# RWKV scan of a diffusion layer: inverse by four-quarter products and a TensorE transpose, and later slots for some operand jobs

## The edit

The four blocks that a chunk and direction have for `Z` and `T` are laid out so that the head picks the partition half and the diagonal block lies along the free axis. With that each product reads one half of the partitions and writes either half, and consecutive matmuls use all four 64x64 quarters of the array instead of two. The products Z x T and VectorE's addition to `T` are gone: `T` is now a TensorE transpose of `TD` (two 128x128 per chunk and round), put in PSUM beside Z and copied by ScalarE after Z. GpSimd no longer starts `T`; it copies the finished diagonal blocks into `TT` ahead of the chain, which VectorE did before. The front jobs are placed anew: the last operand products of direction 1 and the bonus go from the rounds into the chain, the first transposes (KT0, BT0) into rounds 5 and 6. The two fills (bf16 matmuls whose results nobody reads) between the steps of round 6 are gone, and the fills of the chain are arranged differently. The next tile's pair products wait for the keys (`s_kb`) instead of the whole front.

```diff
-    (J_DEC0, J_DEC1, J_NORM, J_RATE0, J_RATE1, J_VT, J_ST, J_SCAN1, J_SUB1, J_KEYS1, J_NONE0, J_NONE1, J_NONE2, J_BONUS) = range(14)
+    (J_DEC0, J_DEC1, J_RATE0, J_RATE1, J_NORM, J_VT, J_ST, J_OPA0, J_OPB0, J_SCAN1, J_SUB1, J_KEYS1, J_OPA1, J_OPB1,
+     J_KT0, J_BT0, J_KT1, J_BT1, J_BONUS) = range(19)
+    BEFORE_TURNS, TURNS = range(J_KT0), (J_KT0, J_BT0, J_KT1, J_BT1, J_BONUS)
+    NO_JOB = None
+    SLOTS = ((J_DEC0, J_DEC1, J_RATE0), (J_RATE1, J_NORM, J_VT), (J_ST, J_OPA0, NO_JOB), (J_OPB0, J_SCAN1, NO_JOB),
+             (J_SUB1, J_KT0, J_KEYS1), (NO_JOB, J_BT0, NO_JOB))
+    CHAIN_AT = {CT: (J_OPA1, J_OPB1), 1: (J_KT1,), 2: (J_BT1,), 3: (J_BONUS,)}
...
+        pair = lambda b: F[b][:, :].rearrange("p (k n) -> p k n", k=2)
+        products = lambda b: pair(b)[:, :, 0:(GROUPS[b][1] - GROUPS[b][0]) * P]
+        turned_T = lambda b: pair(b)[:, :, 2 * P:2 * P + (GROUPS[b][1] - GROUPS[b][0]) * P]
...
-                def t_start(b):
-
-                    for p in range(*GROUPS[b]):
-                        g_.tensor_tensor(T[:, p, :, :].rearrange("p (e h) n -> p e h n", e=2), Mq[:, ORDER[p], 0:2, :, :],
-                                         levels[:, 0, :, :].unsqueeze(2).broadcast_to([P, 2, 2, HD]), ALU.mult)
-                    g_.drain()
-                    flat = wide_of(T, b).rearrange("p c q n -> p (c q) n")
-                    g_.tensor_tensor(flat, flat, eye[:, :].unsqueeze(1).broadcast_to([P, (GROUPS[b][1] - GROUPS[b][0]) * NPROB, HD]), ALU.add).then_inc(s_ti, 1)
-
...
+                for b in range(NGR):
+                    g_.wait_ge(s_tt, i * ND + ND - NGR + b + 1)
+                    for hs in HALVES:
+                        g_.drain()
+                        ins = g_.tensor_copy(TT[hs, CHUNKS[b], :, hs], wide_of(TD, b)[hs])
+                    ins.then_inc(s_diag, 1)
...
-                for at, dr, which in ((J_VT, 0, (0, 1)), (J_ST, 0, (2,)), (J_KEYS1, 1, (0, 1)), (J_NONE1, 1, (2,))):
...
                 for rd in range(TOP):
-                    nq = NPROB if rd < TOP - 1 else 2
                     def evict(b):
                         act.wait_ge(s_z, i * NS + NGR * rd + b + 1)
-                        act.activation(wide_of(Z, b)[:, :, 0:nq, :], ps_of(b_z(b), b, nq), ACT.Copy).then_inc(s_zs, 1)
+                        if rd < TOP - 1:
+                            dst = flat_of(Z, b).rearrange("p c (x n) -> p x c n", x=2)
+                            act.activation(dst, products(b).rearrange("p x (c n) -> p x c n", n=P), ACT.Copy)
+                        else:
+                            dst = wide_of(Z, b)[:, :, 0::2, :].rearrange("p c x n -> p x c n")
+                            src = products(b).rearrange("p x (c n) -> p x c n", n=P)[:, :, :, 0:HD]
+                            act.activation(dst, src, ACT.Copy)
+                        dst = flat_of(T, b).rearrange("p c (e n) -> p e c n", e=2)
+                        act.activation(dst, turned_T(b).rearrange("p e (c n) -> p e c n", n=P), ACT.Copy).then_inc(s_t, 1)
...
-                        if not last and PER_ROUND * rd + b < NSLOT:
-                            front(PER_ROUND * rd + b, i + 1, 1 - m)
+                        if not last:
+                            front(SLOTS[rd][b], i + 1, 1 - m)
                         if rd == TOP - 1:
                             act.wait_ge(s_dtt, i * NS + NGR * rd + b + 1)
                             for dr, hs in enumerate(HALVES):
-                                ins = act.activation(TT[hs, CHUNKS[b], 2 * dr:2 * dr + 2, HALVES[1 - dr]], ps_of(b_z(b), b, 2)[hs], ACT.Copy)
+                                src = products(b)[hs].rearrange("p h (c n) -> p c h n", n=P)[:, :, :, 0:HD]
+                                ins = act.activation(TT[hs, CHUNKS[b], 2 * dr:2 * dr + 2, HALVES[1 - dr]], src, ACT.Copy)
-                if not last:
-                    front(J_KT0, i + 1, 1 - m)
-                    if not last and n in TURN_AT:
-                        front(TURN_AT[n], i + 1, 1 - m)
+                    if not last:
+                        for job in CHAIN_AT.get(n, ()):
+                            front(job, i + 1, 1 - m)
...
-                    if l < TOP:
-                        for q in range(NPROB):
-                            for hs in HALVES:
-                                last = pe.matmul(ps_of(b_z(b), b)[hs, c, q, :], Mo[hs, p, q, :], TD[hs, p, q, :], start=True, stop=True)
-                    else:
-                        g = ORDER[p]
-                        for h in range(2):
-                            for dr, hs in enumerate(HALVES):
-                                os_ = HALVES[1 - dr]
-                                last = pe.matmul(ps_of(b_z(b), b, 2)[hs, c, h, :], Mq[os_, g, 2, h, :], TT[os_, g, 2 * dr + h, os_], start=True, stop=True)
+                    for dr in range(2):
+                        o = slice(c * P + dr * HD, c * P + (dr + 1) * HD)
+                        if l < TOP:
+                            for h, hs in enumerate(HALVES):
+                                for x, xs in enumerate(HALVES):
+                                    last = pe.matmul(products(b)[hs, x, o], Mo[xs, p, 2 * dr + h, :], TD[xs, p, 2 * dr + h, :],
+                                                     start=True, stop=True)
+                        else:
+                            x, xs = 1 - dr, HALVES[1 - dr]
+                            for h, hs in enumerate(HALVES):
+                                last = pe.matmul(products(b)[hs, x, c * P:c * P + HD], Mq[xs, ORDER[p], 2, h, :],
+                                                 TD[xs, p, 2 * dr + h, :], start=True, stop=True)
+                for c, p in enumerate(range(*GROUPS[b])):
+                    for dr in range(2):
+                        last = pe.transpose(turned_T(b)[:, dr, c * P:(c + 1) * P], TD[:, p, 2 * dr:2 * dr + 2, :].rearrange("p h n -> p (h n)"), ident[:, :])
                 last.then_inc(s_z, 1)
 
             def t_step(i, n):
                 b, l = steps[n]
-                pe.wait_ge(s_zs, i * NS + n + 1)
-                if l == 1:
-                    pe.wait_ge(s_ti, i * NGR + b + 1)
-                else:
-                    pe.wait_ge(s_t, i * ND + n - NGR + 1)
+                pe.wait_ge(s_t, i * NS + n + 1)
                 pe.sem_inc(s_pe_turn, 1)
                 for c, p in enumerate(range(*GROUPS[b])):
-                    if l == TOP:
-                        for h in range(2):
-                            for dr, hs in enumerate(HALVES):
-                                last = pe.matmul(ps_of(b_z(b), b, 2)[hs, c, h, :], T[hs, p, 2 * dr + h, :], Z[hs, p, h, :], start=True, stop=True)
-                    else:
-                        for q in range(NPROB):
-                            for hs in HALVES:
-                                last = pe.matmul(ps_of(b_z(b), b)[hs, c, q, :], T[hs, p, q, :], Z[hs, p, q, :], start=True, stop=True)
+                    for dr in range(2):
+                        o = slice(c * P + dr * HD, c * P + (dr + 1) * HD)
+                        if l < TOP:
+                            for x, xs in enumerate(HALVES):
+                                for h, hs in enumerate(HALVES):
+                                    last = pe.matmul(products(b)[xs, h, o], T[hs, p, 2 * dr + x, :], Z[hs, p, 2 * x + dr, :], start=True, stop=True)
+                        else:
+                            x, xs = dr, HALVES[dr]
+                            for h, hs in enumerate(HALVES):
+                                last = pe.matmul(products(b)[xs, h, c * P:c * P + HD], T[hs, p, 2 * dr + x, :], Z[hs, p, 2 * (1 - dr), :],
+                                                 start=True, stop=True)
                 last.then_inc(s_dtt, 1)
...
-            def turn(n, i, m, last):
-
-                if not last:
-                    front(n, i + 1, 1 - m)
-                elif n != J_KT0:
-                    fill(3)
+            def chain_jobs(n, i, m, last):
+
+                for job in CHAIN_AT.get(n, ()):
+                    if not last:
+                        front(job, i + 1, 1 - m)
+                    else:
+                        fill(3)
...
-                pe.wait_ge(s_front, i + 1)
+                pe.wait_ge(s_kb, 2 * i + 2)
...
-                    if rd == TOP - 1:
-                        turn(J_KT0, i, m, last)
                     for b in range(NGR):
                         if b == 1:
                             z_step(i, NGR * rd + 2)
-                        if not last and PER_ROUND * rd + b < NSLOT:
-                            front(PER_ROUND * rd + b, i + 1, 1 - m)
-                        if rd == TOP - 1 and b:
-                            fill(2)
+                        if not last:
+                            front(SLOTS[rd][b], i + 1, 1 - m)
                         t_step(i, NGR * rd + b)
+                pe.wait_ge(s_full, i * NGR + 1)
                 fill(3)
                 pe.wait_ge(s_full, i * NGR + NGR)
```

(83 more changed lines are left out.)

6 lines of the change are left out of this document (removed).

## The computation

```python
def wkv7_scan(r, w, k, v, kk, a, s0, reverse):
    def step(S, inp):
        r_t, w_t, k_t, v_t, kk_t, a_t = inp
        sa = jnp.einsum('bhij,bhj->bhi', S, -kk_t)
        S = (S * w_t[:, :, None, :] + sa[..., None] * (kk_t * a_t)[:, :, None, :]
             + v_t[..., None] * k_t[:, :, None, :])
        y = jnp.einsum('bhij,bhj->bhi', S, r_t)
        return S, y
```

## The kernel as it stood

| | |
|---|---|
| time of the kernel, median of 3 (lowest, highest) | 2625.44 us (2624.58, 2629.59) |
| span of the profiled execution | 2623.2 us |
| TensorE busy in it | 2420.0 us (92%) |
| VectorE, ScalarE, GpSimd busy in it | 1013.8, 636.3, 358.7 us |
| stretch of the scan read below (one tile: pair products from 689.46 us, next rounds from 706.17 us) | within 420 to 1260 us |

### One profiled run, no edit

One profiled execution on the slowest core, in us unless ns is written; L12 is line 12 of the kernel. 1 busy time (PEld: TensorE's weight loads), 2 busy tenths in 40 slices (PEclk: granted clock), 3 DMA queues, 4 the chain that ended last, 5 costly groups with the idle time before them and its releaser, 6 DMA issues. The chain is left out here.

```text
span 2623.2 us, 58506 instructions
## 1 busy us (share of the span) xinstructions
PE 2420.0 (92%) x26407; PEld 1542.2 (59%) x26407; DVE 1013.8 (39%) x1770; ACT 636.3 (24%) x1207; POOL 358.7 (14%) x402
## 2 busy tenths in 40 slices
PE   6999997689998999989799669999999999999997
PEld 4999995587787787778695423333333333333333
DVE  3344311658467576574345511212121212121214
ACT  2121222435435445343320101111111111111111
POOL 0000000315315225134003400000000000000000
PEclk8999998799999999999899779999999999999998
DMA  9363331010000000000191199999999999999984
GB/s 353 131 220 101 115 115 61 20 45 4 27 26 5 27 26 5 27 8 5 42 319 63 58 396 390 404 383 404 382 404 384 404 383 405 386 402 383 405 333 160
DMA packets 181022, 538.28 MB, mean 205 GB/s; under 512 B 13382, under 2 KB 54054, under 8 KB 180648
## 3 DMA queue, kind: packets, MB, share of 16 engines
q1 hardware_dynamic: 176872, 523.17, 52.4%
q0 software_dynamic: 2976, 10.16, 1.8%
q10 hardware_dynamic: 928, 1.23, 0.1%
HBM read 504.15 MB, written 30.38 MB: 204 GB/s over the span
## 5 line engine op out<-in xcount | busy, mean ns | idle before, releaser
L1827 PE MATMUL ps_h_lat<-w_piece,xT 128*64 128x512 f32 x2048 | 457.2, 599 | 9.9 <-DVE hidden L1953 7.5
L1827 PEld LDWEIGHTS ps_h_lat<-w_piece,xT 128*64 128x64 f32 x2048 | 145.9, 138 | 314.5 <-issue 314.5
L1947 DVE TENSOR_TENSOR hidden<-sigmoid_lat,ps_h_lat 64x1024 f32<-64x1024 f32 x32 | 39.1, 1223 | 506.5 <-ACT sigmoid_ctx L1720 506.5
L1852 PE MATMUL ps_y_lat<-w_piece,hiddenT 128*64 128x512 f32 x1024 | 232.6, 596 | 0.0
L1836 PE MATMUL ps_h_ctx<-w_piece,xT 128*16 128x512 f32 x2048 | 226.1, 593 | 0.0
L325 PE MATMUL ps_in<-hT_hi,w_in_hi 128*128 128x320 f32 x752 | 173.7, 312 | 2.6 <-issue 2.6
L671 POOL TENSOR_TENSOR Mo<-x,levels_sb 128x256 f32<-128x256 f32 x200 | 161.7, 831 | 99.0 <-PE ps_scan L920 99.0
L325 PE MATMUL ps_in<-hT_lo,w_in_hi 128*128 128x320 f32 x752 | 172.0, 310 | 0.0
L325 PE MATMUL ps_in<-hT_hi,w_in_lo 128*128 128x320 f32 x752 | 171.8, 310 | 0.0
L920 PE MATMUL ps_scan<-TT_diag,Mo 64*64 64x64 f32 x3200 | 116.1, 221 | 42.0 <-issue 26.9
L1852 PEld LDWEIGHTS ps_y_lat<-w_piece,hiddenT 128*64 128x64 f32 x1024 | 70.0, 137 | 137.7 <-issue 137.1
(11 more groups left out here) (310 smaller groups left out, 3574.7 us busy)
## 6 DMA issues: line engine op xcount, KB each, us to landing
w_piece<-in_w_e SPq DMA_DIRECT2D x192, 2048.0 KB, 16.7
w_ada<-in_w_ada SPq DMA_DIRECT2D x12, 2048.0 KB, 15.3
w_in_raw<-in_w_in SPq DMA_DIRECT2D x23, 1024.0 KB, 6.3
rkv_scratch<-projected SPq DMA_DIRECT2D x24, 320.0 KB, 6.5
rkv_T<-rkv_scratch SPq DMA_DIRECT2D x7, 960.0 KB, 5.4
gates_scratch<-projected SPq DMA_DIRECT2D x16, 320.0 KB, 6.8
gate_sb<-gates_scratch SPq DMA_DIRECT2D x8, 640.0 KB, 7.1
x<-in_x_sample SPq DMA_DIRECT2D x8, 512.0 KB, 11.9
```

The costliest lines, as they stand in the source:

```text
L1827: last = pe.matmul(psA[rows, cs], x[:, k, A], w[:, q, cs], start=(k == 0), stop=(k == KD - 1))
L1852: last = pe.matmul(psY[rows, :], hT[:, f, A], w[:, q, c * 512:(c + 1) * 512], start=(hf == 0 and f == 0), stop=(hf == 1 and f == FK - 1))
L1947: v.tensor_tensor(hid[A, :], sg[UP, :], psA[UP, :], ALU.mult)
```

## Measured

New time over old: 0.9861, so faster.

The changed kernel takes 2588.73 us (median of 4 runs, 2585.93 to 2596.02) against 2625.48 us (median of 4, 2624.58 to 2629.59): 36.8 us less, ratio 0.9861, 95% interval 0.9849 to 0.9873. It is faster, by 1.4%, and inside the range of 2500 to 2605 us, but the gain is less than half of the 80 us that were forecast.

What follows compares the result with a forecast made beforehand. TensorE was taken to bound the rounds, with VectorE's and ScalarE's front jobs behind it. Rounds 12 us less, chain 2 us back: 10 us a tile, eight tiles, 80 us; predicted 2545 us, range 2500 to 2605.

Steps and rivals of the forecast that it cites:

- The prices of the new work: In the rounds: 0.45 us a group for pair products on four quarters, about 0.11 us a transpose, 1.1 us a round.
- the 12 that the forecast had for every tile: In the scan's rounds: they were to take 43 to 45 us a tile instead of 55.7, 12 us less.
- TensorE is the limit of the rounds: In the rounds: TensorE, busy 81.59 of 90 us, sets the time; it loses 3.7 us a round, 18 us in five.
- ScalarE and VectorE take over: In the rounds: a bare round takes about 5.3 us; with front jobs ScalarE and VectorE set it at 7 to 8 us.
- 2 us for the moved jobs: In the chain: the moved exponential and operand products stand before the state update and give back 2 us a tile.
- the way to a slower kernel: In the rounds: less busy TensorE gets half clock, 60 us against 55.7; 6 us a tile later, near 2675 us; slower 0.07.

## Review

### Why the prediction was right in direction and more than twice too large

**What set the time.** The change made the kernel 36.8 us faster (2588.7 against 2625.5 us). The rounds of the eight tiles gained 67.6 us, and the chains gave back 33.7. The main cause of the small gain is that the work taken off TensorE was mostly hidden already behind the front jobs of the next tile. With the new products and the jobs in their old slots, rounds 1 to 4 took 39.2 us a tile against 39.6 before, although TensorE was 7 us less busy in them (tile 7 against tile 5 before). Part of that is a lower clock in them, but a round 3 at the upper level throughout took 9.20 us with TensorE busy 5.35, against 8.48 us with 7.75 before. The second cause is the clock: 18 us were lost in four chains that were in part at its lower level (1.2 GHz, granted clock 0.50). That the time still lies inside the range of 2500 to 2605 us is owed to the width of the range.

**The prices of the new work were right.** The forecast put 0.45 us for sixteen products on four quarters and 0.11 us for a transpose; the trace has 0.47 us and, for four with the 0.22 us tail of the last, 0.66 us. In the last tile, which has no front jobs, the rounds fell from 44.47 to 33.14 us, by 11.3 against the 12 that the forecast had for every tile.

**The step that failed first: TensorE is the limit of the rounds, and its saving shortens them.** The forecast read this off TensorE being busy 81.59 of 90 us, and took the rounds with jobs to fall by 12 us, to 43 to 45 us. That window holds pair products and much of the chain as well; in the rounds of a tile alone it was 49.84 of 55.70 us. The rounds fell by 8.0, to 47.8 us, 28 us too little over the eight tiles. In rounds 1 and 2 TensorE was busy 20.43 of 21.70 us before, so it may well have been the limit there, but the next one stood close behind: with 6.1 us less of it busy the two rounds still took 19.79 us. Of the 8.0 us only 3.0 came with the new products (52.8 us with the jobs in their old slots); the other 5.0 came with the jobs' new places. The split is rough, as the granted clock over the rounds was 0.87 with the old slots and 0.94 with the new.

**The step behind it: ScalarE and VectorE take over, at 7 to 8 us a round.** Rounds 1 and 2 took 10.0 us each, rounds 3 and 4 6.8 and 6.2 us, and in rounds 1 and 2 (19.79 us) ScalarE was busy 14.27 us and VectorE 11.82. Neither of them is the limit by its load.

**What holds the rounds instead.** It is no single engine. Doing every transpose twice, 6.6 us more of TensorE a tile, made the rounds 1.1 us longer; doing ScalarE's new copy of `T` twice, 7.2 us more, made them 3.3 us longer in the execution that was traced (2622.2 us, with the median at 2604.7); doing VectorE's addition ahead of its jobs made them 1.3 us longer where a gain of 3 to 6 was expected. What did shorten a round was a shorter job: with ScalarE's logarithm, exponential and table loads of the key norm cut down to one copy, round 2 fell from 9.9 to 8.1 us, and rounds 1 and 2 together from 19.9 to 18.6 us. The kernel fell to 2574.3 us, but of these 14 us only 6.7 came from the rounds of the eight tiles; some 7.5 came from the chains, two of which took 36 to 37 us and not four. The jobs form a series of their own: TensorE writes one PSUM tile, ScalarE reads it, only then may TensorE write the next job, and each engine has the steps of the round behind the job in its program. The timeline after the change shows it in round 1 of tile 5 (start, length, engine):

```profile
897.74 1.13 PE L843 MATMUL ps_scan<-lora,w_dec 64*128 64x512 f32 x4
...
898.95 1.28 ACT L700 ACT_TABLE_LOAD   x1
...
900.24 1.26 ACT L700 ACTIVATE sg<-ps_scan,par_cur 128x512 f32<-128x512 f32 x2
901.56 0.49 PE L843 MATMUL ps_scan<-lora,w_dec 64*128 64x128 f32 x4 [1.47 <-ACT sg L700]
...
901.98 0.69 PE L951 MATMUL ps_scan<-Z,T 64*64 64x64 f32 x32
```

The second job's matmul starts 3.8 us after the first, when the table load and two sigmoids are done, TensorE has stood idle for 1.47 us, and the round's next product (L951) comes only behind it. The table load takes 1.28 us here; the Trainium skill (ScalarE: Activation LUTs, What ACT_TABLE_LOAD costs) gives about 1283 ns, and the trace agrees. That this series explains all of rounds 1 and 2 is argued: one link of it was tested. With the norm cut short, rounds 5 and 6 grew by 1.5 us, and why is open, since the lower clock came at other places too.

The Trainium skill (TensorEngine Tiling (Array Packing), PSUM Bottleneck) says that tiling does not speed up the copies out of PSUM, which may become the bottleneck after a fourfold speedup of TensorE. Here, where the products became twice as fast, the copies count in part: with the copy of `T` doubled, some 7 us more of ScalarE a tile, the tile without jobs became 4.5 us longer and those with jobs 3.3 us.

**The chain: 2 us right, the clock missed.** The forecast gave the chain 2 us for the moved jobs. At the upper clock it measured 31.9 against 29.8 us. Two lines of the chain of tile 5 show where:

```profile
946.20 0.73 ACT L738 ACTIVATE e_T<-sg 128x640 f32<-128x640 f32 x1
...
967.04 1.25 PE L863 MATMUL ps_scan<-bonus,headones_sb 128*128 128x512 f32 x4
```

The exponential stands ahead of ScalarE's next copy of the chain, and the bonus product ahead of TensorE's last update; up to the first product of the next chunk the chain is 0.9 us longer, and from the first product of the last chunk on another 1.1 us.

The lower clock was in the forecast only as the way to a slower kernel, with all rounds at half clock. It came in smaller pieces and at another place. In the changed kernel the granted clock falls to 0.50 in round 6 of four tiles and lasts 12 to 15 us into the chain, whose 254 matmul records then take 36.3 to 37.2 us instead of 32. In tiles 1 and 3 it falls too, but only for the last 3.4 us or so ahead of the chain; in tile 5 it stays up. In ten microseconds that end 4.5 us ahead of the chain TensorE was busy 6.4 to 7.7 us in the six tiles whose clock fell, and 8.70 us in tile 5. Why the fall lasts 3.4 us in two of the six and 17 us in four is open. More work for TensorE in the rounds brought the chains back: with four matmuls whose results nobody reads added to each step of rounds 5 and 6 all chains were at 32 us and the kernel took 2577.5 us, and with every transpose done twice the chains were at 32.1 us. So the cause is, as far as these runs show, how little TensorE does in the rounds. The two fills that the change took out of round 6 do not bring it alone: with them left out of the kernel before, the chains stayed at 29.8 us and the time at 2624.4 us (ratio 0.9998). Whether putting them back into the changed kernel would be enough was not tried.

**The balance.** The forecast lacks 43 us: 28 in the rounds and 18 in the chains, less 3 us by which the first tile of the scan began earlier (at 480.40 instead of 483.53 us). Of the 28, the one tile that had no lower clock in the rounds and the chain was 0.8 us below the mean of seven in its rounds, so by this one tile some 6 us may be the clock's as well.

### What to carry to other kernels

Before taking work off the busiest engine, look for a stretch of the same code without the side work (here the last tile) and price the change in both: the gain was 11.3 us there and 8.0 us in the tiles with side work, of which some 3 us came from the engine's own saving. Where several engines step through jobs in program order and pass one buffer between them, busy shares of 72 to 94% say nothing of the limit; shorten or move a job. And when an engine whose clock follows its work gets less to do, read the granted clock of the stage behind it: cheap matmuls whose results nobody reads gained 11 us here.

### What the runs showed of the hardware

- Work added to TensorE made the kernel faster twice: transposes doubled, 2581.3 us against 2588.7 with the granted clock over the scan at 0.99 instead of 0.93, and fills in two rounds, 2577.5 us at 0.98.
- A stretch at the lower level of the clock cost less than half of its length: a chain with 12.5 us of it took 4.4 us more (36.3 against 31.9 us). That part of the chain waits for other engines is the likely reason.
- 64x64 products that go round all four quarters took 0.47 us for sixteen, against 0.93 us on two. From the start of a group's last product to the start of the first 128x128 transpose it is about 0.15 us: the transpose starts at 895.94 us, and the products, whose last record ends at 896.01 us, last 0.22 us each.
